# First operand chunk after the embedding gates, and the level masks, each made at another place in the order

**Trace summary.** One profiled execution on the slowest core, in us unless ns is written; L12 is line 12 of the kernel. 1 busy time (PEld: TensorE's weight loads), 2 busy tenths in 40 slices (PEclk: granted clock), 3 DMA queues, 4 the chain that ended last, 5 costly groups with the idle time before them and its releaser, 6 DMA issues.

```text
span 2235.3 us, 25705 instructions
## 1 busy us (share of the span) xinstructions
PE 2118.6 (95%) x9829; PEld 1731.9 (77%) x9829; DVE 830.8 (37%) x1403; ACT 491.6 (22%) x954; POOL 1495.2 (67%) x797
## 2 busy tenths in 40 slices
PE   7999999999899978999999998999998988999996
PEld 5887888888787754888888887787886777888885
DVE  3342222211413777222221123665336325555302
ACT  5122111012321433211111133133111123222101
POOL 7787777788666200677777776653476874777773
PEclk9999999999999889999999999999999988999998
DMA  4222233333222000232333332211232321222332
GB/s 155 85 95 85 94 96 101 99 96 104 79 88 87 29 1 1 81 104 94 99 98 104 94 94 79 73 67 48 62 95 73 106 75 66 96 101 94 98 96 71
DMA packets 63781, 187.89 MB, mean 84 GB/s; under 512 B 6712, under 2 KB 16208, under 8 KB 63696
## 3 DMA queue, kind: packets, MB, share of 16 engines
q1 hardware_dynamic: 62496, 184.08, 25.7%
q10 hardware_dynamic: 1200, 2.63, 0.4%
HBM read 184.59 MB, written 2.10 MB: 84 GB/s over the span
## 4 chain that ended last, share of the span: by engine, by line
PE 88%; DVE 7%; POOL 2%; ACT 1%; issue 1%; DMA 1%; SPq 0%; DVEq 0%; ACTq 0%
PE stream_bank L789 27%; PE stream_bank L790 27%; PE stream_bank L791 27%; POOL s_ring_low L696 1%; PE work_bank L1100 1%; POOL s_ring_high L694 1%; PE work_bank L783 1%; PE work_bank L1306 1%; PE work_bank L1265 0%; PE work_bank L1041 0%; PE work_bank L1200 0%; PE work_bank L1090 0%; PE work_bank L771 0%; PE work_bank L1019 0%; PE work_bank L999 0%
## 5 line engine op out<-in xcount | busy, mean ns | idle before, releaser
L694 POOL TENSOR_TENSOR s_ring_high<-s_ring,s_zero 128x1024 fp32r<-128x1024 f32 (+2 forms) x362 | 656.6, 1814 | 674.2 <-DMA s_ring<-in_w_odd_out 168.9
L696 POOL TENSOR_TENSOR s_ring_low<-s_ring,s_ring_high 128x1024 fp32r<-128x1024 f32 (+2 forms) x362 | 829.0, 2290 | 28.4
L789 PE MATMUL stream_bank<-s_hn,s_ring_high 128*128 128x512 f32 x1672 | 658.7, 394 | 10.2 <-DVE s_hn L1855 3.8
L790 PE MATMUL stream_bank<-s_hn,s_ring_high 128*128 128x512 f32 x1672 | 654.2, 391 | 0.0
L791 PE MATMUL stream_bank<-s_hn,s_ring_low 128*128 128x512 f32 x1672 | 654.1, 391 | 0.0
L789 PEld LDWEIGHTS stream_bank<-s_hn,s_ring_high 128*128 128x128 f32 x1672 | 315.7, 189 | 78.7 <-issue 7.9
L791 PEld LDWEIGHTS stream_bank<-s_hn,s_ring_low 128*128 128x128 f32 x1672 | 315.4, 189 | 67.2
L790 PEld LDWEIGHTS stream_bank<-s_hn,s_ring_high 128*128 128x128 f32 x1672 | 315.9, 189 | 65.5
L789 PE MATMUL stream_bank<-s_act,s_ring_high 128*128 128x512 f32 x528 | 205.4, 389 | 0.0
L790 PE MATMUL stream_bank<-s_act,s_ring_high 128*128 128x512 f32 x528 | 205.4, 389 | 0.0
L791 PE MATMUL stream_bank<-s_act,s_ring_low 128*128 128x512 f32 x528 | 205.4, 389 | 0.0
(11 more groups left out here) (379 smaller groups left out, 2394.0 us busy)
## 6 DMA issues: line engine op xcount, KB each, us to landing
s_ring<-in_w_up SPq DMA_DIRECT2D x132, 512.0 KB, 3.5
s_ring<-in_w_down SPq DMA_DIRECT2D x24, 512.0 KB, 3.5
s_ring<-in_w_merge SPq DMA_DIRECT2D x24, 512.0 KB, 3.6
s_ring<-in_w_down SPq DMA_DIRECT2D x24, 448.0 KB, 3.3
s_ring<-in_w_ple SPq DMA_DIRECT2D x20, 512.0 KB, 3.5
s_ring<-in_w_odd SPq DMA_DIRECT2D x17, 512.0 KB, 3.5
s_ring<-in_w_even SPq DMA_DIRECT2D x16, 512.0 KB, 3.5
s_ring<-in_w_gla SPq DMA_DIRECT2D x13, 512.0 KB, 3.2
```

The source lines that it names most:

```text
L694: nc.gpsimd.tensor_tensor(hi, ring[:, s, 0:n], zero[:].to_broadcast([P, n]), ALU.add).then_inc(w_high, 1)
L696: nc.gpsimd.tensor_tensor(ring_low[:, s, 0:n], ring[:, s, 0:n], hi.bitcast(F32), ALU.subtract).then_inc(split_ready[s], 1)
L789: nc.tensor.matmul(o, w(0), x(0), start=start, stop=False)
L790: nc.tensor.matmul(o, w(0), x(1), start=False, stop=False)
```

**Timings so far.**

| | before |
|---|---|
| median of three runs | 2236.44 us (2233.7 to 2239.81) |
| profiled execution, own time | 2237.02 us |
| profiled execution, span | 2235.3 us |
| TensorE busy, share of the span | 2118.6 us, 95% |
| VectorE / ScalarE / GpSimd busy | 830.8 / 491.6 / 1495.2 us |
| mean granted TensorE clock | 0.975 |
| chain that ended last | TensorE 88%, VectorE 7%, GpSimd 2% |

**Computes.**

```python
for layer in range(2):
    hn = rmsnorm(h, g_mix[layer])
    h = h + mixer(hn, ...)                    # begins with hn @ w_in
    h = h + swiglu(rmsnorm(h, g_ffn[layer]), w_gate[layer], w_up[layer], w_down[layer])
    gate = jax.nn.sigmoid(rmsnorm(h, g_ple[layer]) @ w_ple_gate[layer])
    h = h + gate * (p[layer] @ w_ple_proj[layer])
# third block: begins with rmsnorm(h, norm_mix_pre) @ w_in_2
```

**Change tried.** It consists of two parts. GpSimd splits the units of `ffn0` before it builds the masks, and goes on with `ple0` behind them. In `ple`, chunk 0 of the next `hn` is made inside the loop over the gates, ahead of the last sigmoid on ScalarE and ahead of the last gate's product on VectorE; the table load for the logarithm comes behind all chunks of `high` and no longer ahead of them. The wait for the last gate output stays with chunk 0.

```diff
@@ GpSimd
             split_stage("even_out")
 
+            split_stage("ffn0")
+
             masks = Steps(pool, masks_ready)
...
             for name, units, _, _ in STAGES:
-                if units and name not in ("even_in", "even_out"):
+                if units and name not in ("even_in", "even_out", "ffn0"):
                     split_stage(name)
@@ ScalarE, ple
                 for c in range(DC):
+                    if c == DC - 1:
+                        high(next_stage, 0, lambda: stream.wait_full(scalar, g + 2 * DC - 1))
                     stream.wait_done(scalar, g + DC + c)
                     nc.scalar.activation(sigmoids[:], tmp[:, c % 2, :], ACT.Sigmoid).then_inc(gate_ready, 1)
                     h_ready(scalar, next_stage, c)
                     square(next_stage, c, h[:, c, :])
+                for c in range(1, DC):
+                    high(next_stage, c)
                 scalar.preload_act_table_set(LNEXP)
-                for c in range(DC):
-                    high(next_stage, c, lambda: stream.wait_full(scalar, g + 2 * DC - 1))
                 rsqrt_guess(NT)
@@ VectorE, ple
                     nc.vector.tensor_tensor(tmp[:, c % 2, :], stream.bank(n)[:], rstd_row[:], ALU.mult).then_inc(stream.done[n % BANKS], 1)
+                    if c == DC - 1:
+                        low(next_stage, 0)
                     stream.wait_done(dve, g + c)
...
-                for c in range(DC):
+                for c in range(1, DC):
                     low(next_stage, c)
```

**Estimate beforehand.** TensorE was taken to bound the kernel: 5.5 us at each of two embedding ends (11 us), plus 6 us at the feed-forward less 0.8 (5 us), summed to 16 to 17 us, so 2220 us, range 2214 to 2227.

**Outcome.** Run time went down by 0.65%.

The changed kernel takes 2220.8 us, median of 5 runs (2220.26 to 2225.29), beside 2236.44 us (2233.2 to 2239.81) before: a ratio of 0.9935, 95% interval 0.9924 to 0.9945, or 15.6 us less. The profiled execution took 2220.8 us with a span of 2219.1 us; the mean granted TensorE clock is 0.981, before 0.975.

The account below looks back on a forecast made before the run.

Parts of the forecast that it names:

- The two embedding boundaries: At the end of both embeddings, where TensorE stands still 7.0 us each time: 5.5 us gained, twice, 11 us.
- the clock: At an embedding's end: chunk 1 starts 6.6 us earlier at full clock; if the clock still falls, 4.1 to 5.5 us left.
- The masks: At the first feed-forward: units late by 3.14 and 0.4 us, 12 half-clock matmuls cost 2.4; all 6 us should go.
- 0.8 lost where GpSimd is now late with the first embedding's first unit: Before the first embedding: unit split by 546.2, TensorE wanted it at 545.4; price 0.8 us.
- the strongest way to slower: Masks stall TensorE 8.3 us before the embedding at low clock, boundary waits cost as before: about 2243 us; slower, chance 0.02.

**Why the prediction was right.**

The prediction was 2220 us, and 2220.8 was measured. The main cause is the one it named: TensorE, 95% busy, stood still for 7.0 us at the end of each embedding and for 3.1 us at the first feed-forward, and came out of each wait at half its clock. The change took away most of these waits and, with them, the half-clock stretches: by the starts of the same matmuls it gained 6.8 and 6.6 us at the embeddings and 6.4 at the feed-forward. With the embeddings' part alone the kernel took 2221.9 us beside 2235.2, with the masks' part alone 2229.8. These two differences, 13.3 and 5.4 us, are not clean prices of the parts: in their traces the one also holds 3.3 us and the other 3.1 us gained around a norm behind the third block, where the whole change gained nothing. The mechanism was right, but that the sum came so close is in part luck: two of the prediction's sizes were off, in opposite directions.

The two embedding boundaries were put at 5.5 us each. They gave 6.8 and 6.6 us. The step that was off is the clock: the prediction worked out that chunk 1, the second of the eight pieces of the operand, would start 6.6 us earlier if the clock stayed up, and then took a middle value in case the two shorter waits that are left, measured at 1.6 and 1.0 us, still brought it down. They did not: the granted clock is 1.0 through both boundaries. When ScalarE's table load was put back ahead of the other chunks, the second wait grew to 2.4 us and the clock still stayed up. That kernel's trace also sizes what the table load's place was worth, 1.4 us a boundary: with the load in the old place the gain was 5.3 us, in the new 6.7. Of a gain of 6.8 us, about 4.5 is waiting (7.0 us before, 1.6 + 1.0 after), and the rest is the first 12 matmuls, which before started 0.43 us apart and now 0.227, or about 12 x 0.2 = 2.4 us. The Trainium skill, page "TensorE: Matmul & The Clock Gate", Part 1, gives the two levels of the clock as 1.2 and 2.4 GHz. The same Part of that page puts 0.427 and 0.216 us from the start of one matmul of 512 columns to the next; the spacings of 0.43 and 0.227 us here agree with the first and lie 5% above the second.

The masks were put at 6 us gained at the first feed-forward, and 0.8 lost where GpSimd is now late with the first embedding's first unit. Measured: 6.4 gained, and 0.87 of waiting there, 1.2 by the starts. What it called the strongest way to slower, the masks' full 8.3 us as a stall, did not happen; its price of about 2243 us does not follow from the terms that it names, which come to about 2241 (8.3 and 2.4 lost, 6 gained), and nothing else hung on it.

What the prediction did not have is a loss of 3.1 us later on: the lead was 19.3 us behind the second embedding and 16.2 at the end, 2.4 of it given back at the head of the third block's linear attention. There VectorE's cumulative sums, which read two operands from SBUF, ran into one of GpSimd's weight splits: one sum took 2.05 us instead of 0.40, beside a split operation of 1.94 us, and ended 0.28 us behind that operation. TensorE waited 3.9 us instead of 1.8 for what follows, and behind this wait its granted clock was 0.60 over the next 4 us. With that split held back until the first exponents, all sums took 0.40 us again and the wait fell to 1.1 us; that VectorE was late because of the split is therefore shown. It brought no time (2220.5 us), since the splits then fell on VectorE's next operations and TensorE waited 5.1 us one step on; by the starts of the matmuls 4.0 us were lost there instead of 2.4. The Trainium skill, page "SBUF — State Buffer", section "Who interferes with whom", says that VectorE and GpSimd share a port pair, that this pair is an exclusive lock, and that a VectorE operation with two SBUF inputs contends for it with a GpSimd operation that reads SBUF. The trace agrees: the sum that began 0.17 us into the split operation ended 0.28 us behind it, less than the 0.40 us that a free sum takes, as a wait for the split's end would have it.

So the sum came out right because its boundary terms, together 2.4 us too small, met a loss of 3.1 us that it did not contain. Why the split meets the sums is open. In the three profiles with the masks moved and no split held, the split began 1.9 to 2.1 us after the first sum and caught one; in the two with the masks in their old place it began 2.25 us after, when the last sum had just started, and caught the operation that follows. What moves it by these 0.2 to 0.3 us was not tried.

**What to carry to other kernels.**

A wait on the engine that bounds the kernel costs more than its length when the engine comes out of it at half its clock, so cutting one long wait into two short ones, with work between, can give back both (here 7.0 us became 1.6 and 1.0, and the clock stayed at full). Look for the operand that needs only data that is ready early, and put its making into the gaps of the two engines that make the last of the new data. When a lead moves through later stages, follow it by the starts of the same instructions in both traces: here an eighth of it was lost where GpSimd's splits met VectorE's operations at another moment. And check that a part tried alone changes nothing else: here each part alone also gained at such a meeting, so that the two gains do not add up to that of the whole.

**What the runs showed of the hardware.**

A small VectorE operation with operands in SBUF can take as long as a GpSimd operation of 1,024 columns beside it, 1.7 to 2.2 us here. Behind the third block the norm's three operations of four columns take 0.16 us each when free. In the changed kernel's trace two of them fall beside a split:

```profile
1850.70 1.89 POOL L694 TENSOR_TENSOR s_ring_high<-s_ring,s_zero 128x1024 fp32r<-128x1024 f32 x1 [29.97 <-DMA s_ring<-in_w_up]
1850.78 1.82 DVE L1839 TENSOR_TENSOR s_rt<-s_rs 128x4 f32<-128x4 f32 x1 [0.51 <-ACT s_rs L1389]
...
1852.67 2.34 POOL L696 TENSOR_TENSOR s_ring_low<-s_ring,s_ring_high 128x1024 fp32r<-128x1024 f32 x1
1852.84 2.19 DVE L1848 SCALAR_TENSOR_TENSOR s_rs_col<-s_rt,s_rs 128x4 f32<-128x4 f32 x1
```

TensorE waits 5.0 us there, and in the kernel before it does too, with two of the operations caught (1.86 and 2.19 us). In the kernel with the embeddings' part alone the split began later by 0.1 us against the first of these operations, only one of them was caught (1.74 us), and TensorE waited about 3.0:

```profile
1855.24 0.16 DVE L1837 TENSOR_TENSOR s_rt<-s_rs 128x4 f32<-128x4 f32 x1 [0.51 <-ACT s_rs L1387]
1855.25 1.91 POOL L694 TENSOR_TENSOR s_ring_high<-s_ring,s_zero 128x1024 fp32r<-128x1024 f32 x1 [29.83 <-DMA s_ring<-in_w_up]
1855.44 1.74 DVE L1844 SCALAR_TENSOR_TENSOR s_rt<-s_rt,s_ms 128x4 f32<-128x4 f32 x1
```

One such meeting costs TensorE 2 us of waiting here. One operation is caught, too, in the traces of the masks' part alone, of the kernel with the table load put back and of the one with the split held. By the starts of the matmuls the masks' part alone gains 1.9 us on the kernel before at this norm, and the other three kernels 3.3 each, their stretch at half clock behind it being 6.8 us long instead of 10.2. So a difference of some microseconds between the medians of these kernels need not come from the part that was changed, and only the traces say where it arose.
